# The SSD mixer's state part, skip term and gate held in PSUM banks

### What does this kernel compute?

```python
y = bidir_scan(qc, kb, v_f, v_b, log_a_f, log_a_b)       # per group: masked diagonal part + state part
y = y + xh * d_skip                                      # skip term
y = y.reshape(bsz, s, SSD_INNER) * silu(z)               # gate
yg = y.reshape(bsz, s, SSD_GROUPS, SSD_INNER // SSD_GROUPS)
yg = yg * rsqrt(mean(yg * yg, axis=-1, keepdims=True) + EPS)
y = yg.reshape(bsz, s, SSD_INNER) * norm_g
return y @ w_out
```

### What does the change do?

For each group the decayed state part is written back to its own PSUM bank, and a second addition puts the bank and the skip term together into `hn`; both stand before the flag `s_yie`. The two later additions of the skip term are gone. In `ssd_tile` the sum goes to the diagonal part's bank, and the gate product reads that bank and writes `hn`, or in the last group the bank again. TensorE's wait at a group's start is for that product. ScalarE waits for `s_yie` before its exponentials number 2, no longer before number 0. The last group's squares and scaling read the bank.

```diff
@@ TensorE, start of group g
                 if g:
                     turned_x()
-                    pe.wait_ge(*at("s_add", g - 1))
+                    pe.wait_ge(*at("s_z", (g - 1, 1)))
@@ ScalarE, exps(u)
                     act.wait_ge(*at("s_kept", v))
-                    if u == 0:
+                    if u == 2:
                         act.wait_ge(*at("s_yie", g))
@@ ScalarE, last_root(c)
-                act.activation(xs[1][:, c, :], hn[:, c, 512:D], ACT.Square, accum_out=st[:, 96 + c:97 + c]).then_inc(*done("s_ss", (SG - 1, c)))
+                act.activation(xs[1][:, c, :], PS[:, 7 - c, :], ACT.Square, accum_out=st[:, 96 + c:97 + c]).then_inc(*done("s_ss", (SG - 1, c)))
@@ VectorE, ssd_tile(g, c)
                 dve.wait_ge(*at("s_pv", (g, 2 * c + 1)))
-                i = tt(y, y, PS[:, 7 - c, :], ALU.add)
-                if c:
-                    i.then_inc(*done("s_add", g))
-                    dve.wait_ge(*at("s_add", g))
-                else:
-                    lk(i)
+                o = PS[:, 7 - c, :]
+                lk(tt(o, y, o, ALU.add))
                 dve.wait_ge(*read((("z", g), 1)))
-                tt(y, y, zt[g % 2][:, c, :], ALU.mult).then_inc(*done("s_z", (g, c)))
+                tt(o if g == SG - 1 else y, o, zt[g % 2][:, c, :], ALU.mult).then_inc(*done("s_z", (g, c)))
@@ VectorE, last_scale(c)
-                ts(y, y, st[:, 100 + c:101 + c], None, ALU.mult).then_inc(*done("s_yl", c))
+                ts(y, PS[:, 7 - c, :], st[:, 100 + c:101 + c], None, ALU.mult).then_inc(*done("s_yl", c))
@@ VectorE, ssd(g)
                 for r in range(2):
-                    i = tt(hb(y[:, 1 - r, :]), hb(PS[:, 4 + r, :]),
+                    i = tt(hb(PS[:, 4 + r, :]), hb(PS[:, 4 + r, :]),
                            bc(exv[:, 64 + 32 * r + 8 * g:64 + 32 * r + 8 * g + 8], 2, DH), ALU.mult)
+                lk(i)
+                for r in range(2):
+                    i = tt(y[:, 1 - r, :], PS[:, 4 + r, :], xs[g % 2][:, 1 - r, :], ALU.add)
                 i.then_inc(*done("s_yie", g))
...
                 masked(1)
-                dve.wait_ge(*at("s_yie", g))
-                for c in range(NT):
-                    i = tt(y[:, c, :], y[:, c, :], xs[g % 2][:, c, :], ALU.add)
-                lk(i)
                 if more:
                     ssd_conv(g + 1, 1)
```

### What did one profiled run look like?

The page is one execution under the profiler, slowest core; times in us unless marked ns, Lnnn a source line. Parts: engine busy times, 40 slices in busy tenths (PEclk is TensorE's granted clock), DMA queues, the critical chain, the costliest instruction groups (busy, mean ns, idle before and its releaser), DMA issues. The chain is left out here.

```text
span 1032.6 us, 16072 instructions
## 1 busy us (share of the span) xinstructions
PE 982.2 (95%) x6169; PEld 861.6 (83%) x6169; DVE 486.4 (47%) x993; ACT 624.2 (60%) x1145; POOL 692.9 (67%) x548
## 2 busy tenths in 40 slices
PE   5999998999999898999998899999989998999988
PEld 4898778999999797988876799999977887787776
DVE  3735344444444564876834454444453143233453
ACT  6645657555555784787857655454565568755521
POOL 3976716857577694769678666566679756765654
PEclk9999999999999998999999999999999999999989
DMA  9774425775644564656536465555455756543311
GB/s 332 236 200 149 155 82 174 235 245 183 205 164 137 163 204 125 212 135 225 185 136 230 143 204 165 203 166 201 164 163 176 200 163 196 178 158 123 122 41 42
DMA packets 131946, 178.69 MB, mean 173 GB/s; under 512 B 21457, under 2 KB 94045, under 8 KB 131677
## 3 DMA queue, kind: packets, MB, share of 16 engines
q1 hardware_dynamic: 127693, 169.95, 50.8%
q10 hardware_dynamic: 4176, 7.71, 2.3%
HBM read 176.51 MB, written 5.24 MB: 176 GB/s over the span
## 5 line engine op out<-in xcount | busy, mean ns | idle before, releaser
L511 POOL TENSOR_TENSOR wlo<-raw,whi 128x512 fp32r<-128x512 f32 x512 | 671.8, 1347 | 306.6 <-ACT whi L1177 300.2
L528 PE MATMUL PS<-Th,whi 128*128 128x256 f32 (+2 forms) x1016 | 289.9, 286 | 3.4 <-DVE Tl L1700 2.8
L529 PE MATMUL PS<-Tl,whi 128*128 128x256 f32 (+2 forms) x1016 | 286.4, 282 | 0.0
L530 PE MATMUL PS<-Th,wlo 128*128 128x256 f32 (+2 forms) x1016 | 286.4, 282 | 0.0
L1177 ACT ACTIVATE whi<-raw 128x1024 fp32r<-128x1024 f32 (+1 forms) x149 | 156.0, 1047 | 175.2 <-PE PS L530 125.1
L525 PE MATMUL PS<-whi,Th 128*128 128x512 f32 (+1 forms) x512 | 204.3, 399 | 9.8 <-DVE Tl L1700 4.3
L1773 DVE SCALAR_TENSOR_TENSOR arena<-PS,cols,arena 128x255 f32<-128x255 f32 (+1 forms) x272 | 118.7, 478 | 191.3 <-ACT arena L1306 164.3
L528 PEld LDWEIGHTS PS<-Th,whi 128*128 128x128 f32 (+2 forms) x1016 | 193.8, 191 | 9.6 <-issue 5.6
L526 PE MATMUL PS<-wlo,Th 128*128 128x512 f32 (+1 forms) x512 | 198.1, 387 | 0.0
L527 PE MATMUL PS<-whi,Tl 128*128 128x512 f32 (+1 forms) x512 | 198.1, 387 | 0.0
L529 PEld LDWEIGHTS PS<-Tl,whi 128*128 128x128 f32 (+2 forms) x1016 | 193.8, 191 | 1.8 <-issue 0.7
(11 more groups left out here) (233 smaller groups left out, 1035.4 us busy)
## 6 DMA issues: line engine op xcount, KB each, us to landing
raw<-in_ffn_w_up_dram SPq DMA_DIRECT2D x44, 1024.0 KB, 5.1
raw<-in_ffn_w_down_dram SPq DMA_DIRECT2D x22, 1024.0 KB, 4.9
raw<-in_w_in_dram SPq DMA_DIRECT2D x22, 1024.0 KB, 5.1
raw<-in_c_w_in_dram SPq DMA_DIRECT2D x16, 1024.0 KB, 5.3
raw<-in_ab_w_in_dram SPq DMA_DIRECT2D x14, 1024.0 KB, 5.8
raw<-in_c_w_out_dram SPq DMA_DIRECT2D x8, 1024.0 KB, 5.9
raw<-in_ab_w_out_dram SPq DMA_DIRECT2D x4, 1024.0 KB, 4.9
raw<-in_c_w_in_dram SPq DMA_DIRECT2D x8, 512.0 KB, 5.3
```

Of the source, the lines that this page charges most:

```text
L511: i = nc.gpsimd.tensor_tensor(wlo[n % NLO][:, c:e], raw[n % NRAW][:, c:e], whi[n % NHI][:, c:e].bitcast(F32), ALU.subtract)
L528: mm(o, wh, ah, start=first, stop=False)
L529: mm(o, wh, al, start=False, stop=False)
L530: return mm(o, wl, ah, start=False, stop=last)
```

### What were the times without the change?

| what | value |
|---|---|
| time, median of 3 runs | 1033.54 us (1032.33 to 1033.96) |
| time of the profiled execution | 1034.44 us |
| its span in the trace | 1032.6 us |
| TensorE matmuls | 982.2 us, 95% of the span |
| TensorE weight loads | 861.6 us, 83% |
| VectorE | 486.4 us, 47%, 993 instructions |
| ScalarE | 624.2 us, 60% |
| GpSimd | 692.9 us, 67% |
| mean granted TensorE clock | 0.992 of full |

### Did it help?

The kernel needs nearly the same time, 0.29% less.

| what | before | after |
|---|---|---|
| time, median (13 runs each) | 1033.96 us | 1031.12 us |
| ratio, 95% interval | | 0.9971 (0.9959 to 0.9983) |
| span in the trace | 1032.6 us | 1029.3 us |
| VectorE busy | 486.4 us | 480.2 us |
| ScalarE busy | 624.2 us | 624.1 us |

The account below looks back on a forecast made before the run. It took TensorE to bound the kernel, busy 982.2 of 1032.6 us. Terms of -0.9 (last group), +0.6 (first boundary) and -0.3 us (boundary slack) gave about -0.6 us: 1032.8 us, 8 times in 10 between 1030.9 and 1034.7.

Parts of the forecast that it names:

- within 0.2%: The whole kernel's time stays within 0.2% of before: chance 0.64, against 0.24 for faster and 0.12 for slower.
- That gives some slack back, worth perhaps 0.3 us: Group boundaries: ScalarE's table load and first exponentials go before its wait for the flag (1.14 us), gaining perhaps 0.3 us.
- The two skip additions go: VectorE, each group: skip additions of 1.4 us a group go, but two additions stand before the flag for the exponentials.
- About 0.6 us on: First group boundary: the addition begins only when the diagonal products end, so the gate product's 0.7 us adds about 0.6 us.
- At the next two boundaries ... cancels it: Next two group boundaries: the second addition starts about 0.7 us sooner after a shorter first product, cancelling the added product wait.
- I count 0.9 us off: Last group: shorter product and scaling shorten the chain to the last turn; ScalarE's order holds part back; 0.9 us off.
- take about 0.7 us each: Gate product (median 1.41 us) and last scaling (1.28 us) take about 0.7 us each with PSUM on one side.
- The danger it named: All groups: masks over 1 us later delay the next group's turns through the exponentials; with later boundary releases, 1036 us.

### Why was the prediction near in time and wrong in its sum?

The prediction gave 1032.8 us (1030.9 to 1034.7), and the measured 1031.12 us lies in that range. But it forecast a gain of 0.6 us where about 3.0 us came (ratio 0.9971, 0.9959 to 0.9983), and it gave "within 0.2%" the largest chance. The time lies only 0.2 us above the lower end of the range; that it fell inside is luck more than the sum.

**The main cause.** The gain comes from ScalarE's exponentials and the masks behind them coming sooner in the middle groups, not from the shorter gate product and scaling. The change has two parts. The first puts the skip term into the state part, drops the separate skip additions and moves ScalarE's wait from exponentials 0 to 2; made alone, it gave a ratio to the kernel before of 0.9952 (0.9932 to 0.9971). The second works the gate product, the last squares and the last scaling from PSUM and lets TensorE wait for the product; made alone, it gave 1.0001 (0.9979 to 1.0023). With everything but the moved wait the kernel was slower than before, 1.0029 (1.0012 to 1.0046). Where a saving "in the trace" is named below, it is read from one trace of each kernel, on TensorE's timeline from the state product of the first group to the last turn of the last group; it is 3.66 us for the full change (152.02 to 148.36).

**How it works.** Two things pull together. The skip additions used to stand between the masks, and leaving them out took 1.48 us off the trace by itself. The other 2.0 us of the 3.49 that the first part saves in the trace are a remainder, 0.93 and 1.09 us of it in the stretches between the state products of groups 1, 2 and 3; they come with the moved wait and the longer state part together. With the skip additions left out and the old state part, the moved wait took only 0.27 us off the first of these stretches. By itself, on the old state part, the moved wait gained nothing (ratio 1.0024, 0.9996 to 1.0052): there one VectorE scaling was held for 7.15 us beside GpSimd, and TensorE stood 4.51 us for it. In group 1 before, ScalarE started its exponentials 6.40 us after TensorE's state product (452.66 less 446.26), and GpSimd's selection of the row for exponentials 4, which waits for a DMA into a buffer that the first exponentials must have read, came at 15.21 us:

```profile
452.66 1.29 ACT L1483 ACTIVATE arena<-arena 128x128 f32<-128x128 f32 x4
...
461.47 0.64 POOL L494 TENSOR_SCALAR_AFFINE_SELECT arena<-arena 128x512 f32<-128x512 f32 x1 [3.41 <-DMA arena<-ssd_sums]
...
466.49 0.70 DVE L2066 TENSOR_TENSOR PS<-PS,arena 128x512 f32<-128x512 f32 x1 [1.34 <-ACT PS L1483]
```

VectorE's addition for the mask (the third row) came at 20.23 us. After (state product at 447.94), the three come at 5.28, 14.01 and 19.02 us:

```profile
453.22 1.28 ACT L1483 ACTIVATE arena<-arena 128x128 f32<-128x128 f32 x4
...
461.95 0.64 POOL L494 TENSOR_SCALAR_AFFINE_SELECT arena<-arena 128x512 f32<-128x512 f32 x1 [3.42 <-DMA arena<-ssd_sums]
...
466.96 0.70 DVE L2065 TENSOR_TENSOR PS<-PS,arena 128x512 f32<-128x512 f32 x1 [1.44 <-ACT PS L1483]
```

So 1.1 us at the start of the exponentials is 1.2 us at the masks, through exponential, buffer, DMA and selection. What TensorE gets of it is read behind the masks. Between the start of tile 1's diagonal product in group 1 (L966) and the next group's first product (L943), before:

```profile
467.97 1.10 PE L966 MATMUL PS<-arena 128*128 128x64 f32 x8
469.30 1.10 PE L966 MATMUL PS<-arena 128*128 128x64 f32 x8 [0.23 <-DVE arena L2071]
470.66 1.09 PE L611 MATMUL PS<-cst,arena 128*128 128x128 f32 x8 [0.26 <-ACT arena L1465]
471.96 0.44 PE L611 MATMUL PS<-cst,arena 128*128 128x128 f32 x2 [0.21 <-DVE hn L2004]
472.24 0.61 PE L943 MATMUL PS<-arena 128*128 128x128 f32 x4
```

and with the first part alone:

```profile
468.84 1.89 PE L966 MATMUL PS<-arena 128*128 128x64 f32 x16
470.57 1.38 PE L611 MATMUL PS<-cst,arena 128*128 128x128 f32 x10
471.79 0.61 PE L943 MATMUL PS<-arena 128*128 128x128 f32 x4
```

The piece takes 4.27 us before and 2.95 after, 1.32 less, although the three waits add up to 0.70: the same sixteen matmuls take 2.43 us in two halves with a wait of 0.23 between them, and 1.89 in one go. That is most of the 1.47 us that this group gives. In the outer groups the wait was worth nothing. In the first group ScalarE did not stand at it, and where it was made to, for 1.47 us behind the longer state part, the stretch kept its length (38.04 us against 38.03). In the last it stood 2.83 us, but the exponentials began 5.30 us after the state product before and 5.29 after, as they then waited 3.47 us for GpSimd's selection.

**Point by point.**

- "That gives some slack back, worth perhaps 0.3 us." This is the step that failed, by far the most: it saw the right mechanism (the 1.14 us wait ahead of a table load) and priced it at 0.3 us, where the first part saved 3.49 us, 2.0 of them with the wait. It counted only TensorE's waits for the last scaling (1.3 us) and for the additions at the group ends (0.5 us). TensorE's largest wait in these groups, 2.9 us in five for the masks, and 0.5 us for the turned inputs stood in the same trace and are what ScalarE's chain feeds; after the change they are 1.9 us and nothing, and a short wait costs more than it measures.
- "The two skip additions go" was given no price. Leaving them out alone took 1.48 us off the trace; the times of that kernel (ratio 0.9997, 0.9966 to 1.0028) neither show nor exclude so much.
- "About 0.6 us on" at the first boundary: measured 0.72 us (38.03 us from the state product of group 0 to that of group 1, against 37.31), and nothing where TensorE waited for the addition as before (37.30). Right.
- "At the next two boundaries ... cancels it": this holds only while the masks are late. With the second part alone the two stretches are 0.10 and 0.18 us shorter than before. In the full change the masks come sooner, TensorE reaches the wait sooner and stands 0.63 us each time; against the kernel with the first part alone it loses 0.74 us from the state product of group 1 to that of group 2, and 0.04 from there to group 3.
- "I count 0.9 us off" for the tail: 1.6 us. The chain from the last diagonal product to turn 0 lasted 5.85 us with the old product and scaling (550.74 to 556.59) and 4.65 with the new (549.66 to 554.31), and the next stretch 0.42 us less. The prediction took TensorE's two waits, 0.31 and 0.97 us, as the cap. The first was small only because TensorE ran at half clock then, and so came late itself. With the skip additions left out the chain is the old one, also 5.85 us, with TensorE at full clock, and TensorE waits 1.94 us:

```profile
555.28 0.66 PE L611 MATMUL PS<-cst,hn 128*128 128x128 f32 x4 [1.94 <-DVE hn L2017]
```

The stretch of 552 to 554 us, before and then after; the third number from the end is the granted clock:

```profile
552.00:554.00 2.00, 2.00 (x7) 1.71 (x7) 0.61 (x1) 1.34 (x3) 2.00 (x3) 0.50 0.97 287
```

```profile
552.00:554.00 2.00, 1.59 (x7) 0.95 (x6) 0.66 (x2) 1.99 (x3) 2.00 (x3) 1.00 1.06 369
```

- The gate product and the last scaling with PSUM on one side "take about 0.7 us each": 0.69 and 0.75 us. Right, and the trace shows why they were longer: before, the same product took 0.69 us at 429.25, while GpSimd had nothing to do, and 1.80 us at 432.29, beside its subtractions. The Trainium skill, in SBUF — State Buffer, section "Who interferes with whom", has it that a VectorE instruction with two SBUF inputs contends with a GpSimd instruction that reads SBUF, and one with at most one SBUF input does not, outside the two-port modes; the trace agrees, with 690 to 692 ns for all six products that read PSUM.
- The danger it named, masks that start over 1 us later behind the longer state part, came true in the one kernel that kept ScalarE's old wait (ratio 1.0029). In the full change the moved wait made up for it.

All in all the second part is worth nothing clear: against the kernel with the first alone, the full change has 0.17 us less in the trace, the 1.67 us of the tail less 1.50 at the boundaries, and the two ratios to before (0.9971 and 0.9952) have intervals that meet. How much of the mean gain over many runs is due to stretches at half clock that fall away stays open: how many there are differs from trace to trace.

### What carries over to other kernels?

Before pricing a moved wait, follow what it releases: count how long the engine stands at it, then see whether anything in the loop (a buffer, its refill, the next consumer) starts from what stands behind it, and whether the engine that bounds the kernel waits at the end of that chain. Here a wait of 1.14 us came off almost whole in two groups, and one of 2.83 us gave nothing in the last, where another wait took its place. List all waits of the bounding engine in the stage, the largest first, and take several short ones as dearer than their sum (0.70 us of waits cost 1.32). A short wait of TensorE in a stretch at half clock says nothing of how long the other engine's chain is: take the chain's length from its first to its last instruction. Where VectorE and GpSimd both work from SBUF, a small shift in time (here the start differed by about 0.15 us) can go with 7 us in place of 0.85, so a part of a change can be slower than either the old kernel or the whole.

### What did the runs show of the hardware?

- A VectorE scaling from SBUF to SBUF begun beside GpSimd work took 7.15 and 7.16 us in two kernels and ended only when GpSimd paused: it had begun during one GpSimd selection and was held through that and the seven instructions behind it, which ran without a gap. In the other kernels it took at most 0.92 us. The Trainium skill, in SBUF — State Buffer, section "Summary: rules for kernel authors", says that the second of two contending instructions blocks until the first finishes; here the scaling did not get in between the instructions that followed either.
- After TensorE had stood for 4.51 us its granted clock was 0.50 for some us. In the last group, after waits of 1.3 to 1.8 us, it fell to 0.50 in six of the eight kernels' traces, and not in that of the full change (wait 1.33 us) nor in that without skip additions (1.38 us), though the trace with the state, skip and wait part alone, with a wait of 1.32 us, did show it, and so did that without skip additions and with the wait moved, with 1.38 us. The wait right ahead alone doesn't decide it.
- Sixteen matmuls of 128x64 in fp32 took 1.89 us in one go and 2.43 us when VectorE's mask for the second eight came late, with a listed wait of 0.23 us between them.
